# Second block: the norm's root moved from the inputs of its matmuls to their sums

**Profile.** One profiled execution on the slowest core, in us unless ns is written; L12 is line 12 of the kernel. 1 busy time (PEld: TensorE's weight loads), 2 busy tenths in 40 slices (PEclk: granted clock), 3 DMA queues, 4 the chain that ended last, 5 costly groups with the idle time before them and its releaser, 6 DMA issues.

```text
span 3334.4 us, 49439 instructions
## 1 busy us (share of the span) xinstructions
PE 3281.3 (98%) x18955; PEld 2859.5 (86%) x18955; DVE 2294.6 (69%) x2888; ACT 1274.4 (38%) x1702; POOL 648.4 (19%) x535
## 2 busy tenths in 40 slices
PE   8999999999999999999999999999999999999999
PEld 4888888888888888887888889999888889999887
DVE  4878857878687636556776667856767676865766
ACT  3222233212321224334445344365534444456443
POOL 2202322212220230002242220000323240000222
PEclk9999999999999999999999999999999999999999
DMA  6655514646364433335665654445665655443664
GB/s 223 201 160 173 150 51 145 196 141 193 98 196 149 130 94 87 108 107 150 195 185 148 182 167 135 125 122 150 178 184 169 189 171 159 122 126 113 184 189 146
DMA packets 862984, 507.68 MB, mean 152 GB/s; under 512 B 15061, under 2 KB 843025, under 8 KB 862801
## 3 DMA queue, kind: packets, MB, share of 16 engines
q1 hardware_dynamic: 862432, 503.74, 51.6%
q0 software_dynamic: 368, 1.38, 0.1%
HBM read 504.01 MB, written 1.05 MB: 151 GB/s over the span
## 4 chain that ended last, share of the span: by engine, by line
PE 92%; DVE 4%; ACT 2%; issue 1%; SPq 0%; DMA 0%; POOL 0%; DVEq 0%; ACTq 0%
PE bank L613 18%; PE bank L611 18%; PE bank L615 18%; PE bank L614 18%; PE bank L609 10%; PE bank L608 2%; PE bank L1034 1%; DVE t_full L1562 1%; PE bank L722 1%; PE bank L885 1%; ACT whi_all L1111 1%; PE bank L754 1%; DVE wlo_all L1384 1%; PE bank L932 0%; PE bank L927 0%
## 5 line engine op out<-in xcount | busy, mean ns | idle before, releaser
L1384 DVE TENSOR_TENSOR wlo_all<-raw,whi_all 128x1024 fp32r<-128x1024 f32 (+3 forms) x768 | 1018.9, 1329 | 632.3 <-ACT whi_all L1111 629.5
L1111 ACT CAST whi_all<-raw 128x1024 fp32r<-128x1024 f32 (+3 forms) x768 | 833.5, 1089 | 866.6 <-PE bank L615 559.8
L613 PE MATMUL bank<-xn_two,whi_all 128*128 128x256 f32 (+1 forms) x2848 | 968.5, 340 | 6.0 <-DVE xn_two L1551 3.2
L614 PE MATMUL bank<-xn_two,whi_all 128*128 128x256 f32 (+1 forms) x2848 | 945.0, 332 | 0.0
L615 PE MATMUL bank<-xn_two,wlo_all 128*128 128x256 f32 (+1 forms) x2848 | 944.9, 332 | 0.0
L613 PEld LDWEIGHTS bank<-xn_two,whi_all 128*128 128x128 f32 x2848 | 540.4, 190 | 61.4 <-issue 6.6
L614 PEld LDWEIGHTS bank<-xn_two,whi_all 128*128 128x128 f32 x2848 | 540.6, 190 | 51.1 <-issue 0.7
L615 PEld LDWEIGHTS bank<-xn_two,wlo_all 128*128 128x128 f32 x2848 | 540.1, 190 | 51.6
L611 PE MATMUL bank<-xn_two,whi_all 128*128 128x512 f32 x1540 | 550.3, 396 | 0.0
L1978 POOL CAST h_two<-silu_g 128x256 f32 (+1 forms) x176 | 197.3, 1121 | 1378.8 <-DVE silu_g L1600 771.6
L609 PE MATMUL bank<-xn_two,wlo_all 128*128 128x256 f32 x1760 | 459.3, 281 | 3.2 <-DVE xn_two L1551 0.8
(11 more groups left out here) (281 smaller groups left out, 3835.2 us busy)
## 6 DMA issues: line engine op xcount, KB each, us to landing
raw<-in_ffn_w_in SPq DMA_DIRECT2D x176, 512.0 KB, 3.9
raw<-in_w_in SPq DMA_DIRECT2D x168, 512.0 KB, 3.9
ada_w<-in_ada_w SPq DMA_DIRECT2D x128, 512.0 KB, 4.1
raw<-in_ffn_w_gate SPq DMA_DIRECT2D x88, 512.0 KB, 3.8
raw<-in_ffn_w_up SPq DMA_DIRECT2D x88, 512.0 KB, 4.1
raw<-in_ffn_w_down SPq DMA_DIRECT2D x32, 768.0 KB, 5.3
raw<-in_ret_w_in SPq DMA_DIRECT2D x48, 512.0 KB, 3.9
raw<-in_ffn_w_out SPq DMA_DIRECT2D x32, 768.0 KB, 5.3
```

The costliest lines, as they stand in the source:

```text
L613: pe.matmul(o, whi[s][:, k, :], hi, start=(k == 0), stop=False)
L614: pe.matmul(o, whi[s][:, k, :], lo, start=False, stop=False)
L1111: act.copy(whi[s][:, 0:ks, :], raw[s][:, 0:ks, :]).then_inc(hi_done[s], 1)
L1384: tt(wlo[s][:, 0:ks, :], raw[s][:, 0:ks, :], whi[s][:, 0:ks, :].bitcast(F32), ALU.subtract).then_inc(lo_done[s], 1)
```

**Starting point.**

| what | value |
|---|---|
| time, median of 3 runs | 3337.91 us |
| time of the profiled execution | 3336.21 us |
| its span | 3334.4 us |
| TensorE matmul busy | 3281.3 us (98%) |
| VectorE busy | 2294.6 us (69%) |
| ScalarE busy | 1274.4 us (38%) |
| GpSimd busy | 648.4 us (19%) |
| mean granted TensorE clock | 0.997 |

**Reference program.**

```python
def rms(x):
    return x * lax.rsqrt(jnp.mean(x * x, axis=-1, keepdims=True) + EPS)
def rmsnorm_2(x, g):
    return rms(x) * g
def swiglu_2(h, w_in, w_out):
    a, b = jnp.split(h @ w_in, 2, axis=-1)
    return (jax.nn.silu(a) * b) @ w_out

x = rmsnorm(x, final_g)                      # ends the first block
for l in range(DEPTH):                       # second block, DEPTH = 2
    x = x + 0.5 * swiglu_2(rmsnorm_2(x, ffn1_norm[l]), ffn1_w_in[l], ffn1_w_out[l])
    h = rmsnorm_2(x, mix_norm[l])
    hq, hf, hi, hg, aq, ak, av, ga, gb = jnp.split(h @ w_in[l], split_idx, axis=-1)
    ...
    x = x + merged @ w_out[l]
    x = x + 0.5 * swiglu_2(rmsnorm_2(x, ffn2_norm[l]), ffn2_w_in[l], ffn2_w_out[l])
```

**Modification.** The closing norm and the six norms of the second block are no longer applied to the inputs of the matmuls that follow. Behind each slot of the phase that ends in `x` ScalarE rounds `x` times the norm's gain to the high part, VectorE makes the low part from it, ScalarE squares the chunk, and GpSimd adds the squares. TensorE starts the next phase on these inputs with slots 0 and 1 (the last chunk held back), sums the squares between the two slots and spreads the root behind them. VectorE then multiplies each sum by the root as it leaves its bank: gate and up sums of the four FFNs, and the units `hq` and `hf` of the two mixers, whose Silu and Sigmoid move behind that multiplication. For the other units of a mixer the input with gain and root is still made, behind units 4 to 11. The first block's closing norm is folded into the first of the six (its gain multiplied in, a second sum of squares), and the normed `x` itself is written behind rounds 1 and 2 of the FFN. The `fill` matmuls of these norms go. Tiles move in SBUF to make room. The core of the diff:

```diff
+        for k in range(DC):
+            put(4 + k, "apply", k)
...
-    norm(SEQ, V_FIN, None, "x")
-    count["src"] = "x_fin"
     for l in range(DEPTH):
-        ffn(f"b{l}0", SEQ, None, norm(SEQ, V_N1 + DC * l, None, "split2"))
-        steps.append(("mixer", dict(l=l, norm=norm(SEQ, V_NM + DC * l, None, "split2"))))
+        ffn(f"b{l}0", SEQ, None, norm(SEQ, V_N1 + DC * l, None, "late" if l else "late_final"))
+        steps.append(("mixer", dict(l=l, norm=norm(SEQ, V_NM + DC * l, None, "late_mixer"))))
         count["src"] = f"wout{l}"
-        ffn(f"b{l}1", SEQ, None, norm(SEQ, V_N2 + DC * l, None, "split2"))
+        ffn(f"b{l}1", SEQ, None, norm(SEQ, V_N2 + DC * l, None, "late"))
...
+        def square_tile(k, which=0):
+            if k == 0:
+                return sumsq[:, which * SEQ:(which + 1) * SEQ]
+            return (square, silu_g[0])[which][:, k % 2 * SEQ:(k % 2 + 1) * SEQ]
+        def late_input(a):
+            if a["final"]:
+                return x, xn_two
+            return x2, xg_two if a["applied"] else xn2_two
+        def late_gain(a, k):
+            if a["final"]:
+                return gain_final[:, k:k + 1]
+            return vec[:, a["gain"] + k:a["gain"] + k + 1]
...
+                            if s == 0 and late is not None:
+                                late_sum(late)
                         for w in ready(ks - 1):
                             pe.wait_ge(*w)
                         for s in range(2):
                             block_mm(s, ks - 1, ks, tokens(s), *moving(s, ks - 1)).then_inc(mm_done[s], 1)
+                        if late is not None:
+                            root_spread(late)
...
+            def late_sum(a):
+                sets = 2 if a["final"] else 1
+                pe.wait_ge(ss_late, a["sl0"] + (DC - 2) * sets)
+                pe.wait_ge(sq_act, a["sq0"] + DC * sets)
+                plain_parts = [(square_tile(k), ones) for k in (0, DC - 1)]
+                final_parts = [(square_tile(k, 1), ones) for k in (0, DC - 1)] + [(t, eps) for t, _ in plain_parts]
+                for first, parts in ([(0, final_parts), (2, plain_parts)] if a["final"] else [(0, plain_parts)]):
+                    for c in range(2):
+                        for n, (part, factor) in enumerate(parts):
+                            mm = pe.matmul(bank[4][:, first + c:first + c + 1], part[:, c * P:(c + 1) * P],
+                                           factor[:, 0:1], start=(n == 0), stop=(n == len(parts) - 1))
+                mm.then_inc(stat, 1)
...
+                    if name == f"hq{l}":
+                        if (it, s) == (0, 0):
+                            linear(name, gained, SEQ, ready, last_late=True, late=a["norm"])
                         return
+                    if name == f"att_qk{l}" and (it, s) == (0, 0):
+                        pe.wait_ge(xn, a["norm"]["lo1"] + DC)
                     if ph == "br_b":
                         pe.wait_ge(att["olo"], AH * (l + 1))
+                    source = dict(br_b=attended, hf=gained).get(ph, moving)
                     slot_ready(s, p["first"] + it)
                     for k in range(p["ks"]):
-                        mm = block_mm(s, k, p["ks"], SEQ, *(attended if ph == "br_b" else moving)(s, k))
+                        mm = block_mm(s, k, p["ks"], SEQ, *source(s, k))
...
+            def gained(a, k):
+                xt, two = late_input(a)
+                act.wait_ge(*chunk_ready(a["src"], k))
+                act.activation(two[:, 0, k, 0:SEQ], xt[:, k, 0:SEQ], ACT.Copy, scale=late_gain(a, k)).then_inc(xhi, 1)
+                sets = 2 if a["final"] else 1
+                if k > 2:
+                    act.wait_ge(ss_late, a["sl0"] + (k - 2) * sets)
+                act.activation(square_tile(k), xt[:, k, 0:SEQ], ACT.Square).then_inc(sq_act, 1)
+                if a["final"]:
+                    act.activation(square_tile(k, 1), xt[:, k, 0:SEQ], ACT.Square,
+                                   scale=vec[:, V_FIN + k:V_FIN + k + 1]).then_inc(sq_act, 1)
...
+                if a["late"]:
+                    take_root(a)
+                    if a["applied"]:
+                        act.wait_ge(rstd_spread, a["n"] + 1)
+                        act.copy(root_sb, bank[7][:, 0:SEQ]).then_inc(root_copied, 1)
+                    return
...
+                            if a["norm"]["late"]:
+                                act.wait_ge(g_scaled[p], it + (late_rounds(a, half) + 1))
+                            else:
+                                act.wait_ge(bank_free[s], r + 2)
                             act.activation(silu_g[p][:, 0:T], silu_g[p][:, SEQ:2 * SEQ], ACT.Silu).then_inc(g_act[p], 1)
...
+                def take_scaled(dst, func):
+                    def evacuate(s, k, r):
+                        act.wait_ge(bank_free[s], r + 2)
+                        act.activation(dst[:, k, :], dst[:, k, :], func).then_inc(hg["qf"], 1)
+                    return evacuate
+                takes = dict(att_qk=take_qk, hi=take_values(0), att_v=take_values(2), hq=take_scaled(g_q, ACT.Silu),
+                             hf=take_scaled(g_pr, ACT.Sigmoid), hg=take(g_g, ACT.Silu), gates=take_gates)
+                def apply(k):
+                    act.wait_ge(t_done, a["norm"]["t0"] + k + 1)
+                    act.copy(xn2_hi[:, k, :], t2_full[:, k, :]).then_inc(xhi, 1)
...
+            def gained_low(a, k):
+                xt, two = late_input(a)
+                dve.wait_ge(xhi, a["hi0"] + k + 1)
+                stt(two[:, 1, k, 0:SEQ], xt[:, k, 0:SEQ], late_gain(a, k), two[:, 0, k, 0:SEQ].bitcast(F32), ALU.mult,
+                    ALU.subtract).then_inc(xn, 1)
...
+                def input_normed(it, s):
+                    k = SLOTS * (it - 1) + s
+                    if not 0 <= k < DC:
+                        return
+                    if k:
+                        dve.wait_ge(x_fin, k)
+                    stt(x2[:, k, :], x[:, k, 0:SEQ], vec[:, V_FIN + k:V_FIN + k + 1], bank[7][:, SEQ:2 * SEQ], ALU.mult,
+                        ALU.mult).then_inc(x_fin, 1)
                 for half in range(2):
                     def times_up(it, s, r):
                         if folded(a):
-                            p, n = s // 2, it + folded_rounds(a, half)
+                            p, n, m = s // 2, it + folded_rounds(a, half), it + late_rounds(a, half)
                             two = bank[s][:].rearrange("p (c t) -> p t c", c=2)
                             if s % 2 == 0:
                                 dve.tensor_reduce(silu_g[p][:, SEQ:2 * SEQ], two, AXX, ALU.add).then_inc(bank_free[s], 1)
+                                if late_norm:
+                                    dve.wait_ge(bank_free[s], r + 2)
+                                    dve.wait_ge(rstd_spread, a["norm"]["n"] + 1)
+                                    tt(silu_g[p][:, SEQ:2 * SEQ], silu_g[p][:, SEQ:2 * SEQ], root,
+                                       ALU.mult).then_inc(g_scaled[p], 1)
                                 return
                             up = square[:, p * SEQ:(p + 1) * SEQ]
                             dve.wait_ge(h_full[p], n + 1)
                             dve.tensor_reduce(up, two, AXX, ALU.add).then_inc(bank_free[s], 1)
                             dve.wait_ge(bank_free[s], r + 2)
+                            if late_norm:
+                                tt(up, up, root, ALU.mult).then_inc(u_scaled[p], 1)
+                                dve.wait_ge(u_scaled[p], m + 1)
                             dve.wait_ge(g_act[p], n + 1)
                             tt(silu_g[p][:, 0:T], silu_g[p][:, 0:T], up, ALU.mult).then_inc(h_full[p], 1)
...
+                    if ph in ("hq", "hf"):
+                        dve.wait_ge(root_copied, l + 1)
+                        tt((g_q if ph == "hq" else g_pr)[:, k, :], bank[s][:, 0:SEQ], root_sb,
+                           ALU.mult).then_inc(bank_free[s], 1)
                     if ph == "br_b":
                         after_act("gates", 2 + it, s)
                         tt(gates_b[:, k, :], bank[s][:, 0:SEQ], gates_b[:, k, :], ALU.mult).then_inc(bank_free[s], 1)
                     split_lo(s, r + 1, p["ks"] if it + 1 < p["rounds"] else next_ks[p["name"]])
+                    if ph == "hf" and k:
+                        forget(k - 1)
+                def forget(k):
+                    dve.wait_ge(hg["qf"], 2 * HH * l + HH + k + 1)
+                    link(tsc(g_pr[:, k, :], g_pr[:, k, :], lb1[:, l, k:k + 1], lb[:, l, k:k + 1], ALU.mult, ALU.add))
+                def apply(k):
+                    gain = a["norm"]["gain"]
+                    if k == 0:
+                        dve.wait_ge(rstd_spread, a["norm"]["n"] + 1)
+                    stt(t2_full[:, k, :], x2[:, k, :], vec[:, gain + k:gain + k + 1], bank[7][:, 0:SEQ], ALU.mult,
+                        ALU.mult).then_inc(t_done, 1)
```

(142 more changed lines are left out.)

53 lines of the change are left out of this document (16 added, 37 removed).

**After the run.** Run time went up by 1.2%.

The changed kernel took 3376.95 us (median of 4 runs, 3373.86 to 3381.12) against 3336.57 us before: ratio 1.0121, 95% interval 1.011 to 1.0133. It is slower by about 40 us.

A forecast was written before the change was run, and what follows sets the result against it. TensorE was taken to bound the second block except at the norms; 3338 - 44 (gaps) + 44 (FFNs) + 22 (mixers) = 3360 us. Predicted were 3358 us, range 3305 to 3378, with 0.64 for slower.

The forecast's parts named there:

- the gaps: At the second block's norms, TensorE's gaps of 19.5 us (closing norm) and 7.6 (five others) shrink, giving back about 44 us.
- VectorE's loop has no room: In gate and up slots, two multiplications of 0.42 us lengthen VectorE's 5.65 us loop per pair to about 6.5.
- the slots ahead absorb part: Of an FFN's 22 pairs the slots ahead absorb some; 7 us lost in the first half, 3 in the second.
- The 3 us for writing the normed input: In the FFNs, writing the normed input costs 3 us on top of the 41 us lost over four FFNs.
- the FFNs, 44 us forecast: Loss in the four FFNs: 41 us from VectorE's longer loop and 3 more for writing the normed input.
- the mixers, 22 us forecast: In hq and hf the chain takes 3 to 4.3 us per unit against 2.9: about 11 us each, 22 in all.
- The other side: VectorE's lag stays within the slots ahead, down phases catch up, only the gaps count: 3294 us; chance 0.28 for faster.

**Why the prediction was right, and where it was too small.**

Forecast were 3358 us, between 3305 and 3378, and slower as the likeliest outcome; measured were 3377 us, 1 us below the upper end, ratio 1.0121 (1.011 to 1.0133). Direction and mechanism were right; two costs were too small by 19 us together, and that the time still fell into the range is luck in part.

**The main cause.** The multiplication by the root was put into a loop that runs from VectorE over ScalarE and back to VectorE in every slot: VectorE takes the sum from its bank and multiplies it, ScalarE applies Silu and only then rounds the next weights, and VectorE waits for that rounding before it splits the weights and may touch the next bank. This loop took 5.5 to 5.7 us for a gate and an up slot before, 5.59 on the average, as much as TensorE needs for the two, and the change made it 6.35 to 6.44. TensorE then waited for weights. With ScalarE rounding the weights ahead of its activation, in FFNs and mixers, and every multiplication still there, the time fell from 3377 to 3290.3 us; in the FFNs alone this gave 51.5 us, in the mixers alone 33.2. With the order kept and the multiplications left out of the FFNs it fell by 48.4 us. So it takes both, the multiplication and its place ahead of the rounding; VectorE's work alone does not cost the 86.6 us.

**Right: the gaps are worth some 44 us.** The prediction took 19.5 us for the closing norm with the one behind it and 7.6 for each of the five others, less the sums and spreads that stay. In the changed kernel the starts of the phases came 40 us earlier in all, and with ScalarE's order turned in FFNs and mixers the kernel was 46 us faster than before.

**Right: VectorE's loop has no room, though it is busy 69% of the time.** The step from 5.65 to about 6.5 us per pair was read from the timeline before, where VectorE stood 1.50 to 1.64 us idle in each pair for ScalarE and not for TensorE; 6.35 to 6.44 was measured. This idle time was of no use to the new multiplications, since both engines work in program order. The Trainium skill says so of these engines ("ACT/DVE/GPSIMD are strict FIFO", Perfetto Trace Analysis, section Tensor Engine Instruction (MATMUL, LD_WEIGHTS)); the trace agrees: VectorE stood still for 1.42 to 1.50 us in each pair while the next sums were ready in their banks. Late in a phase TensorE had ended the other slots and itself waited for the split behind that rounding, up to 0.6 us a pair. As a statement on VectorE's work "no room" would be wrong: with the weights rounded first it did the same operations for two pairs in 10.58 us, where TensorE needs 11.19.

**Right in kind: the slots ahead absorb part.** About 7 us were counted for a first half and 3 for a second; against the run in which ScalarE rounds the weights first in the FFNs, and which has no such waits, the three later FFNs lost 6.9 and 2.6. The 3 us for writing the normed input fit as well: the four pairs of the first FFN in which VectorE does this took 7.14 to 7.22 us instead of 6.35 to 6.44.

**Too small: the FFNs, 44 us forecast, 51.5 measured.** Against that run the gate and up halves of all four FFNs lost 40 us, about as forecast. The sum put nothing for the down phases. They lost 1.0 us in the first half and 1.8 in the second per FFN, 11 us in all: TensorE waited 7.0 us in all for the last chunks of the product, which came late over GpSimd; the rest was not traced to one wait.

**Too small: the mixers, 22 us forecast, 33.2 measured.** This is the larger half of the miss. The length of a unit was right (3 to 4.3 us forecast, 3.04 to 4.09 measured, but for one unit of 4.65 and one of 5.05 in the first mixer). Against the run with the weights rounded first in these units, TensorE's stretch of them lost 9.7 and 10.0 us in the two mixers, where 11 were counted for each. But the price was made from these units alone, and VectorE carries its lag out of them into the work behind, where another 7.4 and 7.7 us were lost: it delayed the keys, the first input of the matmuls that follow, and TensorE waited 5.6 us for them in each mixer, against 0.6 before and 1.1 with the weights rounded first. A load of the activation table, 1.28 us, also stood in the loop once more when Sigmoid followed Silu; VectorE's wait there was 2.76 us instead of 1.48.

**The sums.** Small slips cancel or weigh little. Four FFNs at 7 + 3 us are 40 us, not 41; the closing norm's 22.6 us less a slot of 2.8 are 19.8, not 19.5; the terms add up to 3360 us, not the 3358 forecast. Two slots of TensorE take 5.59 us, not 5.66, and the pair of 5.65 us that was read is one of the longer ones; its neighbours take 5.53.

**The other side.** That the lag would stay within the slots ahead, 3294 us, was given 28% together with all else on the faster side. It is close to what the gaps alone give, 3290.3 us, but this needs ScalarE's order turned.

**What to carry to other kernels.**

Before work is moved behind a pipeline's slots, follow one slot around the engines and write down the loop that closes on itself, waits included; compare it with the bottleneck's time for the same slot. An engine that is busy for 70% can be the one that all others wait for, and idle time that "waits for" a second engine which itself waits for the first is part of the loop. When such a loop grows too long, look first for an operation that needs nothing from it (here the rounding of the next weights) and issue it ahead of the one that does.

**What the runs showed that was not expected.**

The multiplication that makes the gained input's low part on VectorE took 0.96 to 0.97 us in six of the eight chunks ahead of the first mixer and 0.48 in the first and the last, for which GpSimd adds nothing. In the one shown GpSimd's addition of two tiles was running. VectorE and then GpSimd in that phase (start us, us, engine, line):

```profile
1935.87 0.97 DVE L1555 SCALAR_TENSOR_TENSOR xg_two<-x,vec,xg_two 128x256 fp32r<-128x256 f32 x1
...
1954.22 0.48 DVE L1555 SCALAR_TENSOR_TENSOR xg_two<-x,vec,xg_two 128x256 fp32r<-128x256 f32 x1
```

```profile
1935.48 1.07 POOL L2085 TENSOR_TENSOR sumsq<-sumsq,square 128x256 f32<-128x256 f32 x1 [5.66 <-ACT square L1184]
```

The addition ended at 1935.48 + 1.07 = 1936.55, and VectorE's operation at 1936.84, 0.29 us later, less than the 0.48 it takes alone. The Trainium skill (SBUF — State Buffer, section SBUF: two separate sides) has VectorE operations with two inputs in SBUF and GpSimd's reads exclude each other for a whole instruction. The doubled time points that way, the 0.29 us do not fit an operation that began only when the addition had ended; no run here separates the two, so the cause is not shown. No wait of TensorE is put down to this operation in the second block.

TensorE's granted clock was 0.57 to 0.68 of full speed on the mean of the stretch from 1755 to 1760 us in all four experiments (part of it at the lower of its two levels, 1.2 instead of 2.4 GHz), around and behind the 24 one-column matmuls that sum the squares of the closing norm; in the changed kernel, with the same matmuls, it stayed at 1.00. The first gate and up half took 82.5 us with ScalarE's order turned in the mixers alone, which does not touch that half, and 80.9 in the changed kernel: the dip is worth about 1.6 us by that. In the run with both turns it lasted longer (0.75 from 1760 to 1765 us). The kernel before has such a dip too, at its closing norm: 0.59 from 1760 to 1765 us and 0.73 from 1765 to 1770. Why it came in these and not in the changed kernel was not tried.

In the run with ScalarE's order turned in the mixers a load of the activation table cost 1.28 us of ScalarE's time (1985.38 to 1986.66 us), with 0.02 us between it and the operations on either side. The Trainium skill (ScalarE: Activation LUTs, section What ACT_TABLE_LOAD costs) gives about 1.28 us for the load, as measured here, and 1.38 more for a drain; no run here shows the drain.
